# Mixing and feed-forward parts as one stage, the residual's affine pass moved to the down projection, first loads in another order

**Profiler page.** One profiled execution on the slowest core, in us unless ns is written; L12 is line 12 of the kernel. 1 busy time (PEld: TensorE's weight loads), 2 busy tenths in 40 slices (PEclk: granted clock), 3 DMA queues, 4 the chain that ended last, 5 costly groups with the idle time before them and its releaser, 6 DMA issues. The chain is left out here.

```text
span 1431.7 us, 26343 instructions; the slowest of 8 cores (1415.4 to 1431.7 us)
## 1 busy us (share of the span) xinstructions
PE 1153.5 (81%) x7999; PEld 600.8 (42%) x7999; DVE 731.1 (51%) x1494; ACT 623.6 (44%) x1302; POOL 429.9 (30%) x618
## 2 busy tenths in 40 slices
PE   1599878997972665217999997299999999999996
PEld 0255555655552332113444443144444444444443
DVE  0276755776762676001344443146666666627565
ACT  0165654545562223001377778445555555511111
POOL 2244353332425123311266565512222221000000
PEclk8799999999996687558999998589999999999998
DMA  9732049100015699979022221347474534033331
GB/s 127 106 57 52 23 91 166 60 25 16 26 46 112 92 185 145 144 98 206 13 89 74 74 89 53 60 47 88 61 89 61 60 31 45 5 109 119 118 118 59
DMA packets 143353, 115.98 MB, mean 81 GB/s; under 512 B 62534, under 2 KB 127474, under 8 KB 143154
## 3 DMA queue, kind: packets, MB, share of 16 engines
q0 software_dynamic: 107120, 64.64, 33.5%
q1 hardware_dynamic: 36098, 49.67, 11.5%
HBM read 139.98 MB, written 30.27 MB: 119 GB/s over the span
## 5 line engine op out<-in xcount | busy, mean ns | idle before, releaser
L1681 PE MATMUL psum<-arena 128*128 128x512 bf16 (+1 forms) x1760 | 317.3, 344 | 0.7 <-DMA arena<-wup 0.7
L1681 PEld LDWEIGHTS psum<-arena 128*128 128x128 bf16 x1760 | 148.8, 98 | 169.2 <-issue 4.7
L624 PE MATMUL psum<-arena 128*128 128x512 bf16 (+3 forms) x952 | 200.5, 361 | 12.6 <-DMA arena<-wN 6.5
L1698 PE MATMUL psum<-arena 128*128 128x512 bf16 (+1 forms) x748 | 163.5, 381 | 4.3 <-DVE arena L1778 3.3
L792 ACT ACTIVATE arena<-psum,arena 128x256 bf16<-128x256 f32 (+1 forms) x320 | 115.9, 445 | 105.6 <-DVE arena L709 52.5
L580 POOL TENSOR_TENSOR arena<-arena 128x512 bf16<-128x512 f32 (+3 forms) x85 | 93.6, 1105 | 165.6 <-DVE arena L733 111.4
L1404 PE MATMUL psum<-arena 128*128 128x512 bf16 (+1 forms) x640 | 126.0, 352 | 15.1 <-PEq L925 7.6
L624 PEld LDWEIGHTS psum<-arena 128*128 128x128 bf16 (+1 forms) x952 | 102.4, 117 | 82.4 <-issue 23.1
L1790 DVE SCALAR_TENSOR_TENSOR arena<-arena 128x512 f32<-128x512 f32 x88 | 66.1, 752 | 133.0 <-ACT arena L1753 125.3
L1497 DVE TENSOR_TENSOR arena<-psum,arena 128x512 f32<-128x512 f32 (+1 forms) x80 | 44.6, 594 | 134.1 <-PE psum L1412 72.0
L1698 PEld LDWEIGHTS psum<-arena 128*128 128x128 bf16 (+1 forms) x748 | 73.8, 99 | 93.0 <-issue 7.0
(11 more groups left out here) (202 smaller groups left out, 1617.8 us busy)
## 6 DMA issues: line engine op xcount, KB each, us to landing
arena<-cb POOLq DMA_DIRECT2D x64, 256.0 KB, 18.5
arena<-wup POOLq DMA_DIRECT2D x44, 256.0 KB, 5.1
arena<-xp SPq DMA_DIRECT2D x16, 512.0 KB, 3.6
h_scr<-arena POOLq DMA_DIRECT2D x16, 512.0 KB, 2.9
arena<-h_scr SPq DMA_DIRECT2D x16, 512.0 KB, 4.0
y_p<-arena SPq DMA_DIRECT2D x16, 512.0 KB, 2.9
o_scr<-arena SPq DMA_DIRECT2D x48, 132.0 KB, 1.8
arena<-o_scr SPq DMA_DIRECT2D x16, 396.0 KB, 10.0
```

Of the source, the lines that this page charges most:

```text
L624: ins = pe.matmul(w_bank(key, nn, 0, 0, n), jb["x"](kc), jb["W"][:, kc, c0:c0 + nn], start=(kc == 0), stop=(kc == 7))
L1681: ins = pe.matmul(bank(2 * (c % 4) + part, TT_), wu[j % 3][:, kc, part * 128:(part + 1) * 128], hTv[:, kc, t0:t0 + TT_], start=(kc == 0), ...
L1698: ins = pe.matmul(bank(b0 + hf, 512, 0, 0, n), gT[:, j, s0:s0 + n], Wd[:, j, hf * 512:(hf + 1) * 512], start=(j == 0), stop=(j == NJ - 1))
```

**Timings so far.**

| | us |
|---|---|
| median of three executions | 1429.19 (1429.08 to 1433.57) |
| the profiled execution, its own time | 1433.53 |
| its span on the slowest core | 1431.7 |
| TensorE matmuls, busy | 1153.5 (81% of the span) |
| up projection (L1681), 1760 matmuls, busy | 317.3 |
| down projection (L1698), 748 matmuls, busy | 163.5 |
| gates (L1404), 640 matmuls, busy | 126.0 |
| product with w_o (L1429), 272 matmuls, busy | 73.5 |

**Reference program.**

```python
h0 = x @ w_in                       # q, k, v of both attention branches, gate pre-activations ga, gb
oa, ob = attention_branches(h0)     # sliding window (A) and dilated windows (B)
m = sigmoid(ga) * (oa @ w_br_a) + sigmoid(gb) * (ob @ w_br_b)
mix = m @ w_o
z = ALPHA * x + mix
h = (z - mean(z)) * rsqrt(var(z) + 1e-5) * ln1_g + ln1_b
u, v = split(h @ w_up, 2)           # 2 x 2816 columns
a = conv_b + sum(conv_w[j] * ext[:, j:j + t] for j in range(3))   # ext: u behind two earlier rows
f = (gelu(a) * v) @ w_down
y = layernorm(ALPHA * h + f)        # with ln2_g, ln2_b
```

**Modification.**

- No stage for constants: `ident` and its bf16 copy are loaded in `front`. First loads in the order x0, ident, w0, x1, w1, sink, mask, w2, x2; w3 and w4 (for the dilated groups) are issued behind x4 and x5. The load of the first gate weights in `attn_sample` is issued later.
- `mix_ln1` and `ffn` become one block, `mix_ffn`. The first three chunks of the up projection stand between the last products with w_o. Weights and state for the feed-forward part are loaded during the mixing part.
- `place_h` (turned rows to `hT`) goes from ScalarE to VectorE; the f32 normalised copy is gone. What is stored is z before normalisation (`z_scr`), with scale and shift of every block kept in `rs`.
- In the down projection ScalarE normalises the z rows that are read back, GpSimd applies ln1_g and ln1_b, and VectorE then adds them.
- The up projection takes five chunks of 424, 424, 424, 424 and 416 rows, the last one holding 352 prompt rows and the 64 sample rows.

```diff
-        consts(K)
         front(K)
         attn_sample(K)
-        mix_ln1(K)
-        ffn(K)
+        mix_ffn(K)
...
@@ front, gpsimd
             load_x(0)
+            pool.dma_start(out=idb[:, :], in_=I["ident"][:, :]).then_inc(d_id, 16)
             load_w(0)
+            load_x(1)
+            load_w(1)
             pool.dma_start(out=sink[:, 0, :], ...)
             pool.dma_start(out=MQ[:, 0, :], ...)
-            load_w(1)
             load_w(2)
-            load_x(1)
+            load_x(2)
...
-            load_x(2)
-            load_w(3)
-            load_w(4)
...
                     if kind == "X" and a + 2 < NB + 1:
                         load_x(a + 2)
+                        if a in (2, 3):
+                            load_w(a + 1)
@@ mix_ffn
+    upt = [(0, 424), (424, 424), (848, 424), (1272, 424), (1696, 416)]
...
@@ mix_ffn, sync
+            for q, (_, s0, n) in enumerate(subs):
+                sp.wait_ge(v_z, 2 * q + 2)
+                sp.dma_start(out=z_scr[s0:s0 + n, :], in_=xs[q % NX][0:n, 0, :]).then_inc(d_z[q % NX], 16)
...
+            sp.wait_ge(p_up, 2 * NC)
             for i in range(2):
+                load_z(i)
...
+            load_z(2)
+            sp.wait_ge(v_gm, NC)
+            for i in range(2):
+                sp.dma_start(out=lnb1[:, i, :], in_=I["ln"][i:i + 1, :].partition_broadcast(128)).then_inc(d_gc, 16)
...
+            for i, (_, s0, n) in enumerate(subs):
+                if i + 2 < NSUB and i >= 1:
+                    load_z(i + 2)
+                sp.wait_ge(v_y, 2 * (i + 1))
+                sp.dma_start(out=O["y_p"][s0:s0 + n, :] ..., in_=yb[i % 2][0:n, 0, :]).then_inc(d_y[i % 2], 16)
@@ mix_ffn, gpsimd
-            def affine(q):
...
+            pool.wait_ge(d_gc, 48)
+            for i, (_, s0, n) in enumerate(subs):
+                t_ = hb5[i % 3][0:n, 0, :]
+                pool.wait_ge(a_h5, i + 1)
+                pool.tensor_tensor(out=t_, in0=t_, in1=lnb1[0:n, 0, :], op=MUL).then_inc(o_h5, 1)
+                pool.wait_ge(o_h5, 2 * i + 1)
+                pool.tensor_tensor(out=t_, in0=t_, in1=lnb1[0:n, 1, :], op=ADD).then_inc(o_h5, 1)
@@ mix_ffn, tensor
+            for s, sl in enumerate(slots):
+                if sl["gate"] is not None:
+                    gate(*sl["gate"])
+                if sl["out"] is not None:
+                    out(*sl["out"])
+                if s == TAIL + 1:
+                    up(0)
+                if s == TAIL + 3:
+                    up(1)
+                    up(2)
+                if sl["turn"] is not None:
+                    turn_h(sl["turn"])
+            turn_state()
+            for c in range(3, NC):
+                up(c)
@@ mix_ffn, scalar
-                act.activation(out=hh[q % 2][0:n, 0, :], in_=zx[0:n, 0, :], func=AF.Identity, ...).then_inc(a_hn, 1)
-            def place_h(q):
...
+            def residual_rows(i):
+                n = subs[i][2]
+                act.wait_ge(d_hb[i % 3], 16 * (i // 3 + 1))
+                act.activation(out=hb5[i % 3][0:n, 0, :], in_=hb5[i % 3][0:n, 0, :], func=AF.Identity, scale=rs[0:n, i, 0:1], bias=rs[0:n, i, 1:2]).then_inc(a_h5, 1)
...
+            for i in range(2):
+                residual_rows(i)
+            for i, (_, s0, n) in enumerate(subs):
+                if i + 2 < NSUB:
+                    residual_rows(i + 2)
                 act.wait_ge(v_s5, 2 * i + 2)
                 act.activation(out=st5[0:n, 0, 14:15], in_=st5[0:n, 0, 13:14], func=AF.Sqrt, bias=EPS).then_inc(a_s5, 1)
@@ mix_ffn, vector
+            def place_h(q):
+                _, s0, n = subs[q]
+                dve.wait_ge(p_h, q + 1)
+                for kc in range(8):
+                    ins = dve.tensor_scalar(out=hT[:, kc, s0:s0 + n], in0=bank_bf(6 + q % 2)[:, kc * 128:kc * 128 + n], scalar1=gcol[:, 0, kc:kc + 1],
+                                            scalar2=gcol[:, 1, kc:kc + 1], op0=MUL, op1=ADD)
+                ins.then_inc(v_h, 1)
...
-                dve.wait_ge(d_hb[i % 3], 16 * (i // 3 + 1))
+                dve.wait_ge(o_h5, 2 * i + 2)
```

More of the change, by code:

```diff
@@ L172, in build @@
         K.Wbrb = A.alloc([2, D], BF16)
+        K.OFF_WO = A.off
         K.Wo = A.alloc([8, D], BF16)
@@ L177, in build @@
         K.tiles = [(0, 512), (512, 512), (1024, 512), (1536, 512), (SEQ, NTS)]
-        consts(K)
+        K.d_const = K.sem("d_const")
         front(K)
         attn_sample(K)
-        mix_ln1(K)
-        ffn(K)
-    return nc
[L186 to L197, removed]
+        mix_ffn(K)
+    return nc
 def front(K):
@@ L416, in front @@
     d_os = K.d_os
+    d_id = K.sem("f_did")
     def t_done(e, key):
@@ L955, in _ @@
                 pool.tensor_copy(out=spread(pc), in_=Qd[:, pc, :].rearrange("p (g k x) -> p g k x", k=4, x=8)).then_inc(o_qs, 1)
+            for ab in range(2):
+                pool.dma_start(out=K.Wg0[:, :, ab * 512:(ab + 1) * 512],
+                               in_=I["wg"].rearrange("(kc p) n -> p kc n", p=128)[:, :, ab * 1024:ab * 1024 + 512]).then_inc(K.d_wg[0], 16)
             def load_k(i):
@@ L1288, in mix_ln1 @@
     hb3 = [A.alloc([1, D], BF16) for _ in range(2)]
-    hh = [A.alloc([1, D], F32) for _ in range(2)]
-    gcol = A.alloc([2, 8], F32)
-    st3 = [A.alloc([1, 16], F32) for _ in range(2)]
+    off_mix_end = A.off
+    wu_off = A.off
+    wu = [A.alloc([8, 256], BF16) for _ in range(3)]
+    cw = A.alloc([NJ, 3], F32)
+    cb = A.alloc([1, NJ], F32)
+    stT = A.alloc([NJ, 32], F32)
+    ust = A.alloc([2, NJ], F32)
+    usts = A.alloc([NJ, 32], F32)
+    ues = A.alloc([NS, 6], F32)
+    ue = [A.alloc([1, 432], F32) for _ in range(2)]
+    gcol = A.alloc([2, 8], F32)
+    st3 = [A.alloc([1, 14], F32) for _ in range(2)]
+    st5 = A.alloc([1, 16], F32)
+    rs = A.alloc([17, 2], F32)
+    so_p = A.alloc([1, 128], F32)
+    A.at(K.OFF_P2T)
+    a0 = [A.alloc([1, 512], F32) for _ in range(4)]
+    a1 = [A.alloc([1, 512], F32) for _ in range(2)]
+    assert A.off <= K.OFF_WO
+    A.at(K.OFF_WO)
+    Wd = A.alloc([NJ, D], BF16)
+    assert A.off <= off_mix_end
+    A.at(K.OFF_XT_END)
+    gT = A.alloc([NJ, NT], BF16)
+    assert A.off <= K.OFF_P2T
+    A.at(wu_off)
+    so_s = A.alloc([1, DFF], F32)
+    A.at(K.OFF_P2T)
+    lnb1 = A.alloc([2, D], F32)
+    A.at(0)
+    hb5 = [A.alloc([1, D], F32) for _ in range(3)]
+    yb = [A.alloc([1, D], F32) for _ in range(2)]
+    z5 = A.alloc([1, D], F32)
+    lnb2 = A.alloc([2, D], F32)
+    assert A.off <= K.OFF_XT_END
+    wupv = I["wup"].rearrange("(kc p) n -> p kc n", p=128)
+    wdv = I["wdn"].rearrange("(j p) n -> p j n", p=128)
+    upt = [(0, 424), (424, 424), (848, 424), (1272, 424), (1696, 416)]
+    NP = SEQ - 1696
+    NUT = len(upt)
+    NC = NJ * NUT
+    quads = [list(range(q, min(q + 4, NJ))) for q in range(0, NJ, 4)]
+    NQ = len(quads)
+    v4 = lambda ap: ap.rearrange("p (n t) -> p n t", t=4)
     subs = []
@@ L1323, in mix_ln1 @@
     gate_no = {sl["gate"]: g for g, sl in enumerate(sl for sl in slots if sl["gate"] is not None)}
-    out_tile = lambda q: subs[q][0]
-    d_lnb = K.sem("d_lnb")
+    TAIL = 8 * NTI
     d_wg, d_wbr, d_wo = K.d_wg, K.d_wbr, K.d_wo
+    d_gc = K.sem("d_gc")
     d_xs = [K.sem("d_xs%d" % q) for q in range(NX)]
-    d_hh = [K.sem("d_hh%d" % q) for q in range(2)]
+    d_z = [K.sem("d_z%d" % q) for q in range(NX)]
     p_w, a_w, v_w, o_m = K.sem("m_pw"), K.sem("m_aw"), K.sem("m_vw"), K.sem("o_m")
-    p_mix, v_z, v_st, v_rs, a_sq, a_hn, o_h = K.sem("p_mix"), K.sem("v_z"), K.sem("v_st"), K.sem("v_rs"), K.sem("a_sq"), K.sem("a_hn"), K.sem("o_h")
+    p_mix, v_z, v_st, v_rs, a_sq, a_hn, p_h, v_h = (K.sem("p_mix"), K.sem("v_z"), K.sem("v_st"), K.sem("v_rs"), K.sem("a_sq"), K.sem("a_hn"),
+                                                    K.sem("p_h"), K.sem("v_h"))
+    d_cv, d_so, d_wd = K.sem("d_cv"), K.sem("d_so"), K.sem("d_wd")
+    d_wu = [K.sem("d_wu%d" % q) for q in range(3)]
+    p_st, a_st, p_up = K.sem("p_st"), K.sem("a_st"), K.sem("p_up")
+    o_hal, a_u, a_a0, v_cv, a_ge, v_gm, o_us = K.sem("o_hal"), K.sem("a_u"), K.sem("a_a0"), K.sem("v_cv"), K.sem("a_ge"), K.sem("v_gm"), K.sem("o_us")
+    p_so, a_so = K.sem("p_so"), K.sem("a_so")
+    d_ln2 = K.sem("d_ln2")
+    d_hb = [K.sem("d_hb%d" % q) for q in range(3)]
+    d_y = [K.sem("d_y%d" % q) for q in range(2)]
+    p_dn, a_h5, o_h5, v_z5, v_s5, a_s5, v_r5, a_y, v_y = (K.sem("p_dn"), K.sem("a_h5"), K.sem("o_h5"), K.sem("v_z5"), K.sem("v_s5"), K.sem("a_s5"),
+                                                          K.sem("v_r5"), K.sem("a_y"), K.sem("v_y"))
     def filled(e, key):
@@ L1349, in xrows, with mix_done @@
         return I["xp"][t0:t0 + n, :] if t0 < SEQ else I["xs"][t0 - SEQ:t0 - SEQ + n, :]
+    def mix_done(e):
+        e.wait_ge(v_h, NSUB)
+        for q in range(NX):
+            e.wait_ge(d_z[q], 16 * len(range(q, NSUB, NX)))
     with nc.Block() as block:
@@ L1353, in _ @@
         def _(sp):
-            for i in range(2):
[L1355 to L1360, removed]
```

(206 more changed lines are left out.)

300 lines of the change are left out of this document (40 added, 260 removed).

**Estimate beforehand.** The prediction took TensorE to set the end wherever it is full, less any new loop slower than TensorE. Its sum was 1429 - 15 - 40 + 20 = 1394 us, range 1368 to 1416.

**Outcome.** Change in run time: +0.82%.

The changed kernel takes 1442.87 us (median; three executions within 1442.2 and 1443.4) against 1430.41 before: ratio 1.0082, 95% interval 1.0059 to 1.0106. It is slower by 0.8%. A further execution of 1520.28 us, and one each of the kernels of the first and the last experiment, ran with four cores at a lower granted clock (0.82 to 0.85, where the others had 0.90 to 0.92); these count in the medians given but in no ratio and in no range. The profiled execution took 1442.35 us, its slowest core (core 3) spans 1440.8.

A forecast was written before the change was run, and what follows sets the result against it.

The forecast's parts named there:

- 15 us saved at the start: Start of the program: without the constants stage, compute overlaps the loads before the seventh block of x; 15 us off.
- 40 in the mixing part and its seam to the up projection: First narrow gate to first up-projection matmul: of 79.6 us TensorE needs about 35; with 5 of stalls left, 40 off.
- 20 given back in the down projection: Down projection: over 14 looped blocks a new loop slower than TensorE gives back 20 us.
- 10.4 us a block: Down projection loop: transfer 4.0, normalising pass about 1.3, statistics to end of y 5.0; TensorE's 44 matmuls take 9.6.
- the 18 us by which VectorE was to start later: Down projection: VectorE starts some 18 us later, as the first residual stands behind the state copies.
- The seventh block of x: Start of the program: TensorE reaches this block near 60 us instead of 74.66.
- The way to slower that the forecast named: Down projection: z transfers take 7 us, not 4; loop 13.4 us a block, 65 given back; about 1440; slower 0.04.

The follow-up runs named there:

- the first: Changed kernel with ScalarE's normalising pass for block i+2 moved behind the y pass of block i in the down projection; 1390.48 us, ratio 0.9718.
- the last experiment: Changed kernel with the residual's affine pass put back in the mixing part and finished h stored and read back; 1391.62 us, ratio 0.9725.

**Why the prediction was wrong.**

The forecast was 1394 us, from 15 us saved at the start, 40 in the mixing part and its seam to the up projection, and 20 given back in the down projection. Measured: 1442.87 against 1430.41, slower by 0.8%.

**The main cause is the moved affine pass: the down projection went from 173.5 to 236.0 us, which ate all that had been gained ahead of it.** With the pass put back into the mixing part alone, the rest kept, the kernel took 1391.62 us, 0.9725 of the time before, with 173.8 us for the down projection. The move alone thus cost 51 us: 62 in the down projection, less 13 that it saved in the mixing part.

**The step that failed is the term "20 us given back" by the down projection: it measured 62.5.** VectorE's first add of y came 10 us later behind the first down matmul, and the adds then followed each other in 12.33 us on average instead of 9.02. The term had two errors, of which one is large.

- *ScalarE's order puts a transfer into every block's loop: right, and rightly sized.* ScalarE takes the z rows of block i+2 ahead of block i's square root, and their transfer is issued only behind y of block i-1. The forecast was 10.4 us a block (its terms, 4.0 for the transfer, 1.3 for the pass and 5.0 from the statistics to y, make 10.3); with GpSimd's passes left out the loop measured 10.50 on average. The sum made of it was too small: that kernel's down projection took 201.8 us, 28 above before, not 20. The forecast counted 14 blocks against TensorE's 9.6 us, which makes 11, and did not work out the other 9 from the 18 us by which VectorE was to start later. But before the change VectorE was faster than TensorE in this stage: it began 29 us behind the first down matmul and caught up, with adds 9.02 us apart on average, to 6.6 us between the last matmul and the last add. Without GpSimd's passes it began 5 us later and caught up nothing, and ended 34.6 us behind the last matmul: these 28 us are the loss.
- *GpSimd's two passes were given no price at all.* The forecast does not mention them, and its sum holds nothing for them. They run while VectorE makes y, and its last add took 3.19 us instead of 1.23, which brought the block to 12.75 us. Between the kernel without the passes and the changed one lie 34 us of down projection (201.8 against 236.0). In one block of the changed kernel (core 3) VectorE's add started at 1316.30 and ended at 1319.49, 1.08 us after GpSimd's pass, which ran from 1315.26 to 1318.41. In all 15 blocks of this core in which an add met a pass it ended 1.08 to 1.09 us after it: we read this as an add that waited, then did its work.

The Trainium skill, "SBUF — State Buffer", section "Who interferes with whom", says that a VectorE instruction with two SBUF inputs contends with a GpSimd instruction that reads SBUF. The same page of the Trainium skill, section "Summary: rules for kernel authors", adds that the second of the two to issue blocks until the first is done. The trace agrees: 3.19 us beside GpSimd's pass, 1.23 without it.

The two causes overlap. With ScalarE's order alone mended the kernel took 1390.48 us and its down projection 190.8, that is 45 of the 62 us back; with GpSimd's passes alone left out the down projection took 201.8, 34 back; with both, 173.9 and 1374.12 us in all. What one of them leaves is kept to the end, since VectorE also comes to its first add of y later behind the first down matmul (39 us, 34 without GpSimd's passes, 29 before the change; in the changed kernel its first residual, behind GpSimd, keeps it waiting 30.4 us), and only a block time well below TensorE's 9.6 us catches that up: the adds followed each other in 9.56 us on average with the order alone mended, in 8.75 with both.

**The gains were forecast about right in sum, in part by luck.** 59 us were gained ahead of the down projection where the forecast had 55, but 12 of them in a stage that it did not name. The seventh block of x was expected near 60 us and came at 62.92, was 74.66: `front` ended 10.7 us earlier, where the forecast had 15. From the first gate to the down projection 36.0 us came off, where it had 40; from the first narrow gate to the first up-projection matmul 79.6 us became 40.3, and the stretch behind that grew by 6.4.

**One gain was missed.** `attn_sample` became 12.2 us shorter. Before, TensorE waited 23.7 us there for a small mask that lay behind the first gate weights in the queue; after, with the weights issued later, the same instruction waits 13.6 us, for GpSimd's copies. The waits before (us in total, times, longest):

```profile
PE psum L1055 <- DMA arena<-smb: 23.7, 1, 23.7
```

and after:

```profile
PE psum L1048 <- POOL arena L943: 13.6, 1, 13.6
```

This is read from the waits of the two traces; it was not tried by itself.

**The way to slower that the forecast named** had 1440 us. That this is close to the measured time is luck, since its reason was another: transfers of 7 us instead of 4. They landed in 4.0 us as before. The 1.96 us that the last add grew did it instead, on top of the loop through the transfer. All that is slower was given 4 chances in 100, and the range, which ended at 1416, held only the transfer's loop at 4.0 us.

Which part of the 36 us belongs to the barrier, to the up chunks in the tail, and to `place_h` on VectorE was not taken apart. That the affine pass had cost time in the mixing part is shown: with it back there, the stretch from the first gate to the down projection takes 13.4 us more.

**What to carry to other kernels.**

Work that is moved to an idle engine is priced in the loop where it lands: which engine's in-order stream must wait for its input, and which instruction of the bounding engine runs beside it. A wait for a transfer that is put ahead of a short, urgent instruction (here a square root of 0.2 us) puts the transfer into every turn: VectorE waited 3.18 us a block for the square root, and 0.40 with the wait behind it. Where a stage has little slack, as here 7.9 us of VectorE against 9.6 us of TensorE, 2 us from a neighbour are enough to turn the bound over.

**What the runs showed of the hardware.**

GpSimd and VectorE slow each other in f32 `tensor_tensor` of 128x1024 with both inputs in SBUF: VectorE's add 1.23 us alone and 3.19 beside GpSimd's pass, GpSimd's pass 2.36 us alone and 3.15 when it starts inside VectorE's multiply. The multiply itself, issued 0.26 us before the end of GpSimd's first pass, took 1.34 us and ended, as the add did, 1.08 us after that pass. VectorE's other instructions with 512 elements a row kept their lengths beside GpSimd's passes: with ScalarE's order mended, all 32 sums of residual and PSUM on one core and all 32 statistics (a single input) met a pass, and took 0.67 to 0.70 us, as they did before the change.

The clock granted to TensorE while it waited about 13% of the down projection stayed high in the changed kernel: 0.96 from 1236 to 1396 us, where TensorE was busy 138.6 of 160 us (core 3).
